# Eight places for v blocks, a softmax in PSUM, and four u blocks moved around the transposes in a two-layer PEER step

**Profile.** How to read it: one execution, slowest core, us unless ns; L and a number is a source line. 1 busy time by engine, 2 the same in 40 slices (tenths; PEclk the granted TensorE clock), 3 DMA queues, 4 the chain that set the end, 5 groups by cost and what they waited for, 6 DMA issues and landing times.

```text
span 2417.2 us, 38295 instructions
## 1 busy us (share of the span) xinstructions
PE 2293.0 (95%) x12229; PEld 1692.1 (70%) x12229; DVE 1515.6 (63%) x3606; ACT 856.2 (35%) x1679; POOL 1117.8 (46%) x673
## 2 busy tenths in 40 slices
PE   6998999999998999999989789989999999999998
PEld 4777899999996444444477589989999954444443
DVE  3444689888843445555559747988886454555555
ACT  3354344666652000000054444656665510000002
POOL 2513467777794111111159445867778921111110
PEclk8999999999999999999999999999999999999999
DMA  8736646999999999999932033579999999999994
GB/s 326 289 118 269 258 148 223 345 364 367 365 396 357 356 397 399 398 402 407 339 98 87 21 93 104 183 240 366 364 365 374 398 374 388 396 401 406 407 406 178
DMA packets 182074, 735.76 MB, mean 304 GB/s; under 512 B 20433, under 2 KB 21713, under 8 KB 146769
## 3 DMA queue, kind: packets, MB, share of 16 engines
q1 hardware_dynamic: 116016, 392.47, 43.8%
q0 software_dynamic: 36864, 268.45, 28.6%
q10 hardware_dynamic: 29088, 73.54, 7.7%
HBM read 682.35 MB, written 52.04 MB: 304 GB/s over the span
## 4 chain that ended last, share of the span: by engine, by line
PE 62%; DVE 13%; DMA 12%; POOL 8%; issue 2%; ACT 2%; SPq 1%; ACTq 0%; DVEq 0%; POOLq 0%
PE ps L1833 28%; DMA raw<-in_v 9%; PE ps L1547 8%; PE ps L1548 8%; PE ps L1549 8%; POOL w_lo L605 6%; PE ps L1818 5%; DVE ps L1272 2%; PE ps L1594 2%; DMA raw<-in_u 2%; DVE ps L1355 1%; DVE work L1357 1%; DMA keys<-in_mod_w 1%; PE ps L1760 1%; POOL work L677 1%
## 5 line engine op out<-in xcount | busy, mean ns | idle before, releaser
L605 POOL TENSOR_TENSOR w_lo<-raw,w_hi 128x1024 fp32r<-128x1024 f32 x330 | 790.0, 2402 | 511.1 <-ACT w_hi L731 510.2
L1833 PE MATMUL ps<-raw,work 128*128 128x512 f32 x2048 | 891.2, 595 | 26.0 <-DMA raw<-in_v 24.1
L1547 PE MATMUL ps<-h_hi,w_hi 128*128 128x256 f32 (+1 forms) x2560 | 771.3, 301 | 9.9 <-POOL w_lo L605 9.6
L1833 PEld LDWEIGHTS ps<-raw,work 128*128 128x128 f32 x2048 | 386.7, 190 | 529.3 <-issue 490.7
L1549 PE MATMUL ps<-h_hi,w_lo 128*128 128x256 f32 (+1 forms) x2560 | 751.9, 294 | 0.0
L1548 PE MATMUL ps<-h_lo,w_hi 128*128 128x256 f32 (+1 forms) x2560 | 751.8, 294 | 0.0
L1547 PEld LDWEIGHTS ps<-h_hi,w_hi 128*128 128x128 f32 x2560 | 489.8, 191 | 31.4 <-POOL w_lo L605 15.2
L1548 PEld LDWEIGHTS ps<-h_lo,w_hi 128*128 128x128 f32 x2560 | 490.4, 192 | 0.0
L1549 PEld LDWEIGHTS ps<-h_hi,w_lo 128*128 128x128 f32 x2560 | 489.4, 191 | 0.0
L731 ACT ACTIVATE w_hi<-raw 128x1024 fp32r<-128x1024 f32 x330 | 347.3, 1055 | 69.6 <-DMA raw<-in_in 20.5
L986 ACT ACTIVATE ga<-ga (+1 forms) x256 | 53.2, 208 | 804.6 <-DVE uv_stat L1418 227.8
(11 more groups left out here) (201 smaller groups left out, 2335.4 us busy)
## 6 DMA issues: line engine op xcount, KB each, us to landing
raw<-in_u SPq DMA_DIRECT2D x256, 512.0 KB, 5.5
raw<-in_v SPq DMA_DIRECT2D x256, 512.0 KB, 8.1
a_dram<-ga ACTq DMA_DIRECT2D x96, 256.0 KB, 7.0
g_dram<-work ACTq DMA_DIRECT2D x16, 1536.0 KB, 9.5
work<-in_mod_w SPq DMA_DIRECT2D x45, 512.0 KB, 7.0
hots<-in_mod_w SPq DMA_DIRECT2D x44, 512.0 KB, 6.4
work<-a_dram ACTq DMA_DIRECT2D x88, 256.0 KB, 6.9
raw<-in_wq SPq DMA_DIRECT2D x32, 512.0 KB, 5.5
```

The lines of the kernel that those rows point to most:

```text
L605: nc.gpsimd.tensor_tensor(w_lo[:, m % RING, :], raw[:, m % RING, :], w_hi[:, m % RING, :].bitcast(F32), ALU.subtract).then_inc(lo_ready, 1)
L1547: mm(out, w_hi[:, s, cols], h_hi[:, k, first:], start=n == 0, stop=False)
L1833: last = mm(ps[:, Y_DENSE[NT - ND_TILES + t] + half, :], weights[:, t * P:(t + 1) * P], raw[:, s, half * 512:(half + 1) * 512], start=firs ...
```

**Timings so far.**

- time, median of 3: 2416.16 us (2412.31 to 2422.34)
- profiled execution, its own time: 2419.02 us
- span of the profiled execution: 2417.2 us
- busy: TensorE matmul: 2293.0 us (95%)
- busy: VectorE: 1515.6 us (63%)
- busy: GpSimd: 1117.8 us (46%)
- busy: ScalarE: 856.2 us (35%)
- bytes moved: 735.76 MB, mean 304 GB/s
- v sweep of layer 0, of layer 1: about 753 to 1217 us, about 1952 to 2397 us

**Task.**

```python
def peer(h, w_q, sub_keys, u_tab, v_tab):
    q = (x @ w_q).reshape(T, PEER_HEADS, 2, PEER_HALF)
    s = jnp.einsum('thpc,hpnc->thpn', q, sub_keys).astype(jnp.float32)
    s1, i1 = lax.top_k(s[:, :, 0], PEER_TOPK)
    s2, i2 = lax.top_k(s[:, :, 1], PEER_TOPK)
    ...
    top_s, pos = lax.top_k(cand, PEER_TOPK)
    idx = jnp.take_along_axis(cidx, pos, axis=-1).reshape(T, PEER_HEADS * PEER_TOPK)
    g = jax.nn.softmax(top_s, axis=-1).reshape(T, PEER_HEADS * PEER_TOPK).astype(x.dtype)
    ...
        uc = jnp.take(u_tab, ic, axis=0)
        a = jnp.einsum('cd,ckd->ck', xc, uc)
        wgt = gc * jax.nn.gelu(a, approximate=False)
        vc = jnp.take(v_tab, ic, axis=0)
        return jnp.einsum('ck,ckd->cd', wgt, vc)
```

**Change tried.** There are three parts. (1) The v blocks get eight places instead of four, with semaphores of their own; the second four lie in the region in which the gates were staged for their store, so their first loads wait for those stores. The keys of the next layer are loaded behind these first loads instead of ahead of the refills. (2) The softmax of the chosen scores works in PSUM; ScalarE loads the Exp table before it waits for the scores; the gates of the latent tokens are written and signalled before those of the context tokens; the memset of the sparse sum comes behind both. (3) Four of the 32 u blocks at the end of the stage run at its beginning, two before the transposes and two after them; 28 stay at the end, and the 16 sparse steps are spread over those.

```diff
--- before.py
+++ after.py
@@ -83,8 +83,8 @@
 CHUNK = 32
 NCHUNK = ND // CHUNK
 GBLOCKS = ND // TOK
-TAIL = 32
-UBLOCKS = N_KEYS - GBLOCKS - TAIL
+EARLY, TAIL = 4, 28
+UBLOCKS = N_KEYS - EARLY - GBLOCKS - TAIL
 RES = UBLOCKS
 SPILL = N_KEYS - RES
 SPAN = 16
@@ -104,10 +104,10 @@
 SLOT_AT = (0, 2, 4, 5, 7)
 PER_EIGHT = len(SLOT_AT)
 TAIL_STEPS = SLOTS - TABLE_STEPS - N_KEYS // 8 * PER_EIGHT
-TAIL_EVERY = TAIL // TAIL_STEPS
+TAIL_AT = [(n + 1) * TAIL // TAIL_STEPS - 1 for n in range(TAIL_STEPS)]
 STAIR = (4, 16)
 STAIRS = STAIR[0] * TOPK + (TOPK - STAIR[0]) * STAIR[0]
-assert TAIL_STEPS * TAIL_EVERY == TAIL
+assert TAIL_STEPS <= TAIL
 assert PER_EIGHT * (TURN // 8) % UVBUFS == 0
 WBUFS = 4
 
@@ -136,6 +136,11 @@
     _r += 0 if _name[0] == "v" else _count
 BLOCKS = _m
 AHEAD = 10 + LEAD
+
+
+def v_blocks_before(m):
+
+    return sum(N_KEYS for v in ("v0", "v1") if m >= M0[v] + N_KEYS)
 
 SEGS = ((0, 0, CTX), (1, CTX, LAT))
 
@@ -242,6 +247,7 @@
         vals_ps = spare[:, 0:NT * HS * TOPK].rearrange("p (n c k) -> p n c k", n=NT, c=HS)
         quarters, ranks, sides = (spare[:, NT * HS * TOPK + a:NT * HS * TOPK + b]
                                   for a, b in ((0, 64), (64, 128), (128, 256)))
+        e_ps, max_ps = spare[:, 0:NT * P], spare[:, NT * P:NT * P + NT * PEER_HEADS]
         pairs_ps = ps[:, ACC:ACC + 2, :].rearrange("p a b -> p (a b)")
         cand = pairs_ps[:, 0:PEER_HEADS // 2 * STAIRS].rearrange("p (h c) -> p h c", h=PEER_HEADS // 2)
         marks = pairs_ps.bitcast(U32).rearrange("p (h k a) -> p h k a", h=PEER_HEADS // 2, k=TOPK)
@@ -348,12 +354,15 @@
         col_key = region(2, ND, at=col_at)
         col_g = region(ND)
         assert place[0] <= after_topk
+        assert M0["v0"] % RING == M0["v1"] % RING == M0["w1"] % RING
+        v_slots = [raw[:, (M0["v0"] + j) % RING, :] for j in range(RING)] + [
+            work[:, 4096 + n * D:4096 + (n + 1) * D] for n in range(RING)]
         g_in = tuple(t[:, :, :].rearrange("p r d -> p (r d)").bitcast(F32).rearrange("p (c x) -> p c x", c=NCHUNK)
                      for t in (w_hi, w_lo))
 
         hf_flat = hf[:, :, :].rearrange("p k t -> p (k t)")
         uv_rows = (hf_flat[:, 0:2 * D], uv_work, uv_stat[:, :], hots[:, 0:2 * D])
-        y_rows = region(NT, D, at=4096)
+        y_rows = region(NT, D, at=res_at + (2 * A_PAIRS + WBUFS) * ND)
 
 
         small_loaded = sem("small_loaded")
...
@@ -546,18 +557,26 @@
                 stream(f"u{layer}", 0, N_KEYS, 4)
 
                 name, v0 = f"v{layer}", M0[f"v{layer}"]
-                after = ["w1", None][layer]
-                stream(name, 0, RING, RING)
+
+                def load_v(n, at):
+
+                    sp.dma_start(v_slots[at % len(v_slots)], one(io[name], n)).then_inc(v_ready[at % len(v_slots)], 16)
+
+                for j in range(RING):
+                    sp.wait_ge(lo_ready, R0[name] + j - RING + 1)
+                    load_v(j, j)
                 for s in range(2):
                     sp.wait_ge(g_stored[s], 16 * (layer + 1) * (NCHUNK // 2))
                     sp.wait_ge(a_stored[s], 16 * (layer + 1) * (SPILL // 4))
+                for j in range(RING, 2 * RING):
+                    load_v(j, j)
                 if layer == 0:
                     sp.wait_ge(s_done, HS)
                     sp.dma_start(keys[:, :, :], io["keys"][1]).then_inc(keys_loaded, 16)
 
                 for j in range(RES):
                     sp.wait_ge(block_done, v0 + j + 1)
-                    load(name, j + RING, v0 + j)
+                    load_v(j + 2 * RING, j)
                     if j - SPAN in PIECE_AT:
                         n = PIECE_AT.index(j - SPAN)
                         gates(0, 0, n)
@@ -567,13 +586,13 @@
                 def turn(i, final):
 
                     for j in range(TURN):
-                        if final and j >= TURN - RING and not after:
+                        if final and j >= TURN - 2 * RING and (layer or j >= TURN - RING):
                             return
                         sp.wait_ge(block_done, i * TURN + (v0 + RES + j + 1))
-                        if not final or j < TURN - RING:
-                            load(name, i * TURN + (RES + j + RING), v0 + j)
+                        if not final or j < TURN - 2 * RING:
+                            load_v(i * TURN + (RES + j + 2 * RING), j)
                         else:
-                            load(after, j - (TURN - RING), v0 + j)
+                            load("w1", j - (TURN - 2 * RING), v0 + j)
                         span, at = j // SPAN, j % SPAN
                         if at in PIECE_AT and not (final and span):
                             gates(i, span + 1, PIECE_AT.index(at))
@@ -705,7 +724,8 @@
                 q = 2
                 for b in range(UBLOCKS, N_KEYS):
                     low(R0[u] + b, M0[u] + b)
-                    if b % (2 if b < UBLOCKS + GBLOCKS else TAIL_EVERY) == 0:
+                    tail = b - (UBLOCKS + EARLY + GBLOCKS)
+                    for _ in range(TAIL_AT.count(tail) if tail >= 0 else b % 2 == 0 and b >= UBLOCKS + EARLY):
                         gather(layer, q)
                         q += 1
                 for q in range(q, SLOTS):
@@ -724,7 +744,7 @@
 
             def high(i, step, m, wait_free=True):
 
-                count = i * (16 * step // RING) + 16 * (m // RING + 1)
+                count = i * (16 * step // RING) + 16 * ((m - v_blocks_before(m)) // RING + 1)
                 act.wait_ge(raw_ready[m % RING], count)
                 if wait_free:
                     act.wait_ge(block_done, i * step + (m - RING + 1))
@@ -979,7 +999,13 @@
                         ahead(i, 4, m0 + j)
                         resident(i, 4, m0 + j, r0 + j, j)
 
+                gates_taken = []
+
                 def weight(i, per, q):
+
+                    if not gates_taken:
+                        act.wait_ge(gates_ready, layer + 1)
+                        gates_taken.append(layer)
 
                     at = bass.ds(i * per + q, 1)
                     act.wait_ge(dot_done, i * per + (layer * SLOTS + q + 1))
@@ -987,17 +1013,20 @@
                     act.wait_ge(bent, i * per + (layer * SLOTS + q + 1))
                     nc.scalar.activation(wgt[:, at], wgt[:, at], ACT.Copy, scale=gate_s[:, at]).then_inc(wgt_ready, 1)
 
-                rounds(act, UBLOCKS // 4 - 1, kept, peel=layer == 0)
-                kept(0, UBLOCKS - 4, 3)
+                rounds(act, UBLOCKS // 4, kept, peel=layer == 0)
+                nc.scalar.activation(unused[:, :], ones[:, 0:1], ACT.Exp)
                 act.wait_ge(top_ready, layer + 1)
-                nc.scalar.activation(sel[:, 3], sel[:, 3], ACT.Exp).then_inc(exp_done, 1)
-                kept(0, UBLOCKS - 1, 1)
+                nc.scalar.activation(e_ps, e_ps, ACT.Exp).then_inc(exp_done, 1)
+                for j in range(EARLY):
+                    b = UBLOCKS + j
+                    ahead(0, 4, m0 + b)
+                    gelu(layer, 0, 4, m0 + b, r0 + b, j)
 
                 def with_table(i):
                     for j in range(2 * SETS):
-                        b = UBLOCKS + j
+                        b = UBLOCKS + EARLY + j
                         ahead(i, 2 * SETS, m0 + b)
-                        gelu(layer, i, 2 * SETS, m0 + b, r0 + b, j)
+                        gelu(layer, i, 2 * SETS, m0 + b, r0 + b, EARLY + j)
                         s = j // SETS
                         if j % SETS == 0:
                             since(act, g_stored[s], i * 16 + layer * 16 * (NCHUNK // 2))
@@ -1017,11 +1046,12 @@
 
                 rounds(act, GBLOCKS // (2 * SETS), with_table, peel=layer == 0)
                 for j in range(TAIL):
-                    b = UBLOCKS + GBLOCKS + j
+                    b = UBLOCKS + EARLY + GBLOCKS + j
                     ahead(0, 4, m0 + b)
-                    gelu(layer, 0, 4, m0 + b, r0 + b, GBLOCKS + j)
-                    if j % TAIL_EVERY == TAIL_EVERY - 1:
-                        weight(0, 0, TABLE_STEPS + j // TAIL_EVERY)
+                    gelu(layer, 0, 4, m0 + b, r0 + b, EARLY + GBLOCKS + j)
+                    for n in range(TAIL_STEPS):
+                        if TAIL_AT[n] == j:
+                            weight(0, 0, TABLE_STEPS + n)
 
                 v0 = M0[f"v{layer}"]
 
@@ -1388,16 +1418,21 @@
                         settle(stt(gate_s[:, :], sel[:, 1, 0, :], float(N_KEYS), sel[:, 2, 0, :], ALU.mult, ALU.add))
                         nc.vector.tensor_copy(picked[:, :], gate_s[:, :]).then_inc(chosen_ready, 1)
                 best = sel[:, 0].rearrange("p n (h k) -> p (n h) k", k=TOPK)
-                tt(sel[:, 3].rearrange("p n (h k) -> p (n h) k", k=TOPK), best,
-                   best[:, :, 0:1].broadcast_to([P, NT * PEER_HEADS, TOPK]), ALU.subtract).then_inc(top_ready, 1)
-                nc.vector.memset(y_sparse, 0.0)
+                e = e_ps.rearrange("p (g k) -> p g k", k=TOPK)
```

(41 more changed lines are left out.)

**After the run.** New time over old: 0.9879, so faster.

The changed kernel took 2389.27 us (median of 4 runs, 2386.38 to 2391.92), beside 2419.25 us for the kernel before in the same comparison: a ratio of 0.9879 (95% interval 0.985 to 0.9907), 29 us or 1.2% faster. The spans of the two profiled executions differ by 29.7 us (2417.2 and 2387.5), so the two traces can be compared piece by piece.

The account below looks back on a forecast made before the run. The prediction saw TensorE held up by VectorE's softmax before the transposes and by v blocks in the sweeps. It summed -11 - 10 - 2 = -23 us, took off 4 us, and gave 2397 us, range 2386 to 2409.

Parts of the forecast that it names:

- 11 us at the transposes: Before the transposes in both layers: two moved u blocks and a shorter VectorE chain take back 11 us of 12.3 us waiting.
- 12 us in the sweeps over the v blocks: In both layers' v sweeps, where TensorE waits 24.1 us: 10 us from four more places, perhaps 2 us from the keys.
- 4 us to be given back: Behind the transposes: everything starts earlier but transfers stay full, so 4 us is taken off the gain.
- 10 us as the time to transfer the 2 MB: In the v sweeps: 2 MB fetched ahead in the slack, about 5 us at 400 GB/s in each layer.
- A DMA share (busy share of the transfer engines) of 1.01 to 1.02 was read as engines at their limit: At the v sweep's stalls the transfer engines were called full, with slack before and behind (shares 0.92 and 0.81).
- The start of the sweep: At the longest v stall, 6.0 us: loads stay held for stores; 1 MB of keys no longer ahead, perhaps 2 us.
- The price of 0.21 us a matmul: For the moved u blocks: 24 matmuls of 0.21 us each, so two blocks are 10 us against a 7.7 us wait.
- The other side: Eight v loads take bandwidth from gathered rows, so TensorE waits for VectorE, 20 us a layer: 2437 us; chance of slower 0.05.

**Why the prediction was right, and where it wasn't.**

The prediction was 2397 us (2386 to 2409) with 0.76 for faster. The kernel took 2389.3 us: inside the range and the way forecast, 29 us faster where 19 were forecast. The prediction added up three terms: 11 us at the transposes, 12 us in the sweeps over the v blocks, and 4 us to be given back. In the two traces they are about 13.7, 19.6 and 3.6 us (the first and the last are estimates, worked out below). So the terms are there and the middle one was far too small; that the total still lies in the range is owed to a range of 23 us.

**The main cause of the gain is the eight places for v blocks.** With four places and all the rest of the change kept, the kernel took 2410.7 us (2400.5 to 2414.6 in ten runs, against 2386.4 to 2391.9 with eight), 20.3 us of waits for v blocks came back, and the ratio to the kernel before was 0.9962; with eight it is 0.9879. That is about 20 us of the 29. In the traces the sweeps of the two layers are 13.1 and 6.5 us shorter than in the kernel before, and 12.5 and 3.6 us shorter than with four places.

**The step that failed is the size of that term.** The prediction gave it 12 us: 10 us as the time to transfer the 2 MB that four more places hold ahead in each layer, and 2 us at the start. Two things were wrong.

- *A place isn't worth its bytes.* With six places, so half of the bytes, the kernel took 2388.5 us, as with eight. What a place gives is time to land (from the issue of the load to its arrival). With four places a block must land while three others are multiplied, 3 x 3.5 = 10 us, and the chain of waits of the kernel before shows landings of 10 to 13 us at nearly all of the stalls beside a median of 8.1 us. With eight it has seven blocks, 24 us, and the medians of 10.6 and 14.6 us that layer 0 of the changed kernel shows do no harm. That deeper prefetch has its effect through this is my reading of these numbers; shown are the times with four, six and eight places (2410.7, 2388.5 and 2389.3 us). That 1 MB more held ahead would be stock enough isn't excluded by them.
- *A DMA share (busy share of the transfer engines) of 1.01 to 1.02 was read as engines at their limit.* The kernel before moved 394 to 405 GB/s there, the changed one 402 to 414 at the same share. The share doesn't say how much more the engines can move. The Trainium skill, page "DMA: Bandwidth & Descriptors", section "Where 436 GB/s comes from", derives a ceiling of about 435 GB/s from the SBUF ports; by it there was an estimated 7 to 10% of room above 394 to 405 GB/s. The same section puts transfers between HBM and SBUF at about 358 GB/s; the one core that ran here moved more, and the measurement decides. Windows of 50 us and more reached 415 GB/s, short ones of 6 to 7 us 423 and 424 GB/s, below that ceiling; no run shows how near one can come to it.

A stall also costs more than its length. After the 6.0 us stall at the start of layer 0's sweep in the kernel before, the clock granted to TensorE fell (windows: length, busy of five engines, granted clock, share, GB/s):

```profile
767.00:773.00 6.00, 0.10 (x1) 0.11 (x1) 2.43 (x3) 0.50 (x2) 0.94 (x1) 0.91 1.02 423
773.00:780.00 7.00, 7.00 (x10) 2.98 (x11) 0.48 (x1) 0.00 (x0) 0.00 (x0) 0.59 0.80 334
780.00:787.00 7.00, 7.00 (x17) 3.04 (x16) 2.51 (x4) 0.50 (x2) 0.95 (x1) 1.00 0.71 231
```

Ten matmuls started in 7 us at 0.59 (mostly the lower level, 1.2 GHz) where 17 start at full clock: about 3 us more. The prediction counted no such cost.

**The start of the sweep: that step missed.** The prediction gave 2 us for the keys no longer going ahead of the refills. In layer 0 they still go ahead of block 8, whose load took 22.87 us (756.98 to 779.90 us) behind four v blocks and 1 MB of keys, and TensorE stalled for 4.4 us there instead of 6.0 us. Its place was free from about 750.5 us, but in SyncE's program order its load stands behind the second four loads, and these were held for the stores until 754.28 us. With four places, where the keys stand ahead of block 4 as before, the stall was 6.8 us. What the keys and what the hold cost of it wasn't tested.

**The transposes: the size held, the account of it was wrong.** The prediction took back 11 us of 12.3 us of waiting, by two u blocks of 5 us each and a shorter chain on VectorE. Both waits (4.5 and 7.7 us) are gone. Up to the first matmul of the gates' table, with the four blocks that now run ahead of it taken off at 2.9 us each, an estimated 5.1 us are gained in layer 0 (it starts at 422.0 instead of 415.6 us, with 11.5 us to take off) and 8.6 us in layer 1 (396.7 instead of 393.8 us behind the end of layer 0's sweep), a little more than the waits, since the low clock behind them is gone too. Net of what is given back behind it, 10.2 us are gained ahead of the sweeps, and with four places the rest of the change was worth about 9 us (ratio 0.9962, interval 0.9945 to 0.998). But a u block isn't 5 us. The price of 0.21 us a matmul was read from a line right behind the wait, where the clock was low:

```profile
406.00:410.00 4.00, 0.00 (x0) 0.00 (x0) 3.97 (x2) 1.97 (x3) 3.71 (x2) 1.00 0.96 351
410.00:414.00 4.00, 3.47 (x18) 3.47 (x19) 2.26 (x5) 0.00 (x0) 1.34 (x2) 0.57 0.87 294
414.00:418.00 4.00, 3.97 (x34) 3.77 (x33) 4.00 (x11) 1.49 (x5) 0.00 (x0) 1.00 0.63 251
```

At full clock the steps are 0.12 us (chain of the changed kernel: `404.30 0.12 PE ps L1582`), so a block is 24 x 0.12 = 2.9 us and two are 5.8 us, less than the longest wait of 7.7 us. The blocks alone fall short of it by about 2 us; with the old softmax kept and only the blocks moved, 1.6 us of waiting were left in layer 1 and 1.2 us in layer 0.

The other half was underrated. The prediction named the memset, the copy and the table load. The trace shows more: the subtraction, the product and the copy took 3.37, 2.46 and 2.26 us in layer 0, each until a subtraction of GpSimd was over. Through PSUM the subtraction takes 0.56 us in the middle of three subtractions of GpSimd (401.80 us, beside 399.77 to 406.87 us), and the product of the latent tokens' gates 0.42 us (256 values wide, where all 384 were computed before). VectorE's chain became 2.4 us shorter in layer 0, where it now waits 5.5 us for an Exp that stands behind the last resident block on ScalarE, and 4.5 us in layer 1 (7.2 to 2.7 us). With the u blocks not moved and the new softmax alone, the transposes waited 4.9 us in both layers together, and TensorE another 3.7 us at the first blocks of the table. The Trainium skill, page "SBUF — State Buffer", section "Who interferes with whom", says that a VectorE instruction with two SBUF inputs contends with a GpSimd instruction that reads SBUF; its section "SBUF: two separate sides" says that whichever starts first gets the shared ports for the whole instruction. This case's traces agree: the same instruction took 0.56 us with GpSimd idle, 3.37 us when it started in the first of two GpSimd subtractions in a row, and 5.67 us when it started in the first of three (old softmax, moved blocks). They show one thing more: it ended 0.4 us after the last of the row both times, so it also waited for subtractions that started after it.

**The 4 us given back: about the size forecast, in layer 1.** The prediction took 4 us off because what starts earlier meets full transfers. In layer 1 the 28 u blocks between the table and the sweep took 89.7 us, where the 32 of the kernel before took 96.9 us; with four blocks of 2.9 us less, 85.4 us were to be expected, so an estimated 4.3 us are lost. TensorE waited 4.7 us for low parts from GpSimd there instead of 1.1 us, and the last 71 us of the stretch ran at a DMA share of 1.01, as the last 85 us had before. In layer 0 0.7 us were gained by the same count. With four and with six places, where these instructions are the same, the count gives losses of 2.2 to 5.5 us in either layer. That the 16 sparse steps' gathers now fall on 28 blocks instead of 32 would do this; it wasn't tested.

Beside eight places the last microseconds gained ahead of the sweeps don't show in the time. With only the new softmax, or only the moved blocks, layer 0's sweep started 3.3 or 2.5 us later than in the changed kernel (750.3, 749.5 and 747.0 us), and its last matmul started at 1196.5, 1197.7 and 1196.8 us; layer 1 gives the same picture (1926.1, 1924.0 and 1921.3 us; 2367.5, 2366.1 and 2367.0 us). The times were 2389.7, 2388.3 and 2389.3 us. The first two are single runs, and a start of layer 0's sweep differed by 2.5 us between two kernels that are the same ahead of it, so this is seen and not shown, and why the later sweeps were the shorter ones stays open.

**The other side.** The strongest way to slower was that VectorE, kept from its data by eight v loads in flight, would keep TensorE waiting. The mechanism is there, but small and with the gates instead of the gathered rows: pieces of the gates took 15.3 and 16.7 us to land in layer 0's sweep instead of 10.4 and 11.0, VectorE waited 114.5 us for them (11 times) instead of 63.3 us (12 times), and TensorE 5.9 us for VectorE instead of 0.6 us. In the chain of the changed kernel it looks so:

```profile
957.73 16.59 DMA w_hi<-g_dram
...
974.44 0.43 DVE work L1516
...
974.92 38.05 PE ps L1874 x88
```

**What to carry to other kernels.**

To choose the number of places for a streamed operand, compare the landings at the stalls with (places - 1) times a block, not a mean rate with a supposed limit, and expect the gain to stop once they are covered (here at six places or before). Where one engine's short instruction ends each time with another's long one that runs beside it, look for a port that both use: with its result and one operand in PSUM, the subtraction took 0.56 us beside a busy GpSimd instead of 3.37 us. Then look at what the shorter chain waits for next; here it was the Exp on ScalarE. Price a block that is moved also where it is taken away: the stretch at the end of the u stage didn't become shorter by the four blocks in layer 1. And price a matmul from a stretch at full clock, never from the lines right behind a stall.

**What the runs showed of the hardware.**

- The DMA share stood at 1.01 to 1.02 both at 394 and at 414 GB/s, so it doesn't tell how far a stretch is from its limit.
- After some 6 us without a matmul the granted clock of the next 7 us was 0.59, and after the wait at the transposes 0.57 in a window of 4 us; in both cases it was 1.00 in the window behind.
- VectorE's subtraction of 128x384 values from SBUF to SBUF took between 0.56 and 5.67 us by what GpSimd did beside it, and 0.56 us with the result and one operand in PSUM while GpSimd ran; a copy of 128x128 from SBUF to SBUF took 2.26 us and ended within 0.1 us of GpSimd's instruction, and a product of the same size with one operand in PSUM took 0.28 us beside a running one (409.11 us in the changed kernel).
- A VectorE subtraction that was issued during the first of two or three GpSimd subtractions in a row ended 0.4 us after the last of them.
- With v loads four deeper in the queue, transfers land later in layer 0's sweep: gates from 10.4 to 15.3 us, v blocks from 8.3 to 10.6 and 14.6 us, while gathered rows stayed at about 9 us (8.5 to 9.0 before, 8.8 to 9.0 after).
